# Eight-core decoder trunk: value matmuls half a unit later, output weights loaded one piece per head, TensorE transposes in the last cross head

## What was changed

Three things. The two halves of the value matmuls of a unit stand half a unit later in TensorE's order: the first behind the third lane's scores instead of the first's, the second at the unit's end. The first ten pieces of the output weights are asked for one a head, in the fifth unit of heads 2 to 11, instead of all before the first unit; in the last head four pieces are asked for a unit later, and the second group of mid results three units later. In the last head alone the weights are transposed by TensorE through two PSUM banks (16 blocks of 128 by 128 a unit, 10 on the diagonal), and ScalarE copies them to SBUF in four copies a unit, in place of the DMA transposes.

```diff
--- before.py
+++ after.py
@@ -981,8 +981,31 @@
                                                  in1=P[ps][:, 512 - w:512], op=ALU.subtract),
                   R=[("Pb", ps)], W=[("Ab", as_)])
 
+        TB = [(PT[:, :], "PT"), (PS[6][:, :].bitcast(BF16), ("ps", 6))]
+
+        def trans_pe(k, pr):
+            if not 0 <= k < NUN or units[k][0] < NH_B - 1:
+                return
+            h, gq, sb_, diag, ws = lanes(k)
+            tbuf, tkey = TB[pr]
+            at = k % NAT
+            todo = [(jj, i) for jj in range(2) for i in range(4) if not diag or i >= 2 * pr + jj]
+            for x, (jj, i) in enumerate(todo):
+                j = 2 * pr + jj
+                as_ = (k * 4 + i) % NA
+                kb.op("pe", lambda: P_.transpose(out=tbuf[:, jj * 512 + i * 128:jj * 512 + (i + 1) * 128],
+                                                 in_=A[as_][:, j * 128:(j + 1) * 128], identity=IDB),
+                      R=[("Ab", as_), "IDB"], W=[tkey], inc=(x == len(todo) - 1))
+            for jj in range(2):
+                j = 2 * pr + jj
+                i0 = j if diag else 0
+                kb.op("act", lambda: A_.copy(out=AT[at][:, j, i0 * 128:512], in_=tbuf[:, jj * 512 + i0 * 128:(jj + 1) * 512]),
+                      R=[tkey], W=[("AT", at, i) for i in range(i0, 4)])
+
         def trans(k, i):
             h, gq, sb_, diag, ws = lanes(k)
+            if h == NH_B - 1:
+                return
             n = k * 4 + i
             as_, w, at = n % NA, ws[i], k % NAT
             kb.dmat(f"tr{as_}", AT[at][:, 0:w // 128, i * 128:(i + 1) * 128], A[as_][:, 0:w], R=[("Ab", as_)],
@@ -1049,8 +1072,6 @@
         opleft[0] = 0
 
         need(0)
-        for i in range(10):
-            ld_wob(i)
         lastph = [False]
         for k in range(NUN + 2):
             opB.pool_add = True
@@ -1062,12 +1083,16 @@
                 stop_h = min(h + 1, NH_B - 1)
                 pos = k % 10
                 quota = 65 * (pos + 1) // 10 - 65 * pos // 10
+                if pos == 4 and 2 <= h < 12:
+                    ld_wob(h - 2)
                 if h == NH_B - 1:
+                    if pos == 1:
+                        for i in range(12, 16):
+                            ld_wob(i)
+                    if pos == 3:
+                        pre_load(1)
                     if pos == 0:
                         pre_load(0)
-                        for i in range(12, 16):
-                            ld_wob(i)
-                        pre_load(1)
                         opB.load_ln()
                         opB.ldx(0)
                         lastph[0] = True
@@ -1089,14 +1114,13 @@
             if k < NUN:
                 front_mm(k, 0)
                 scan(k, 0)
-            if 0 <= k - 2 < NUN:
-                av(k - 2, 0)
             fill(0)
             if k < NUN:
                 front_mm(k, 1)
                 scan(k, 1)
                 sub(k, 0)
                 trans(k, 0)
+            trans_pe(k - 1, 0)
             fill(1)
             if k < NUN:
                 front_mm(k, 2)
@@ -1104,15 +1128,19 @@
                 sub(k, 1)
                 trans(k, 1)
             if 0 <= k - 2 < NUN:
-                av(k - 2, 1)
+                av(k - 2, 0)
             fill(2)
             if k < NUN:
                 front_mm(k, 3)
                 scan(k, 3)
+            trans_pe(k - 1, 1)
+            if k < NUN:
                 sub(k, 2)
                 trans(k, 2)
                 sub(k, 3)
                 trans(k, 3)
+            if 0 <= k - 2 < NUN:
+                av(k - 2, 1)
             fill(3)
         opB.banks = [4, 5, 0, 1, 2, 6]
         opB.pool_add = False
```

## The program it belongs to

```python
kv = jnp.einsum("bsd,de->bse", x, kv_w)                      # shared K and V
u = jnp.einsum("bsd,de->bse", x, w_in)                       # queries and SiLU gate
q, z = jnp.split(u, [W_B], axis=-1)
...
z = jnp.einsum("bhtd,bhsd->bhts", qb, kp) * scale            # scores of a query block
log_1mb = jnp.where(mask, jax.nn.log_sigmoid(-z), 0.0)
between = lax.cumsum(log_1mb, axis=3, reverse=True) - log_1mb
a = jnp.where(mask, jnp.exp(jax.nn.log_sigmoid(z) + between), 0.0)
outs.append(jnp.einsum("bhts,bhsd->bhtd", a, vp))
...
y = jnp.einsum("bse,ed->bsd", att * jax.nn.silu(z), w_out)
return _layernorm(ALPHA * x + y, ln_g, ln_b)
```

## Where the time went without the edit

| | before |
|---|---|
| median time | 2978.41 us |
| profiled execution: time / span of its slowest core | 2981.32 / 2979.9 us |
| TensorE matmul, busy | 2627.3 us (88%) |
| VectorE, busy | 1922.9 us (65%) |
| ScalarE, busy | 1086.2 us (36%) |
| DMA transposes asked for | 720, median 2.5 us to landing |
| value matmuls L999: TensorE idle before them / ended by a DMA | 204.3 / 158.7 us |

### Profiler output for the unedited kernel

The page is one execution under the profiler, slowest core; times in us unless marked ns, Lnnn a source line. Parts: engine busy times, 40 slices in busy tenths (PEclk is TensorE's granted clock), DMA queues, the critical chain, the costliest instruction groups (busy, mean ns, idle before and its releaser), DMA issues.

```text
span 2979.9 us, 47994 instructions; the slowest of 8 cores (2954.4 to 2979.9 us)
## 1 busy us (share of the span) xinstructions
PE 2627.3 (88%) x13428; PEld 1274.1 (43%) x13691; DVE 1922.9 (65%) x3211; ACT 1086.2 (36%) x2323; POOL 430.3 (14%) x444
## 2 busy tenths in 40 slices
PE   6899999999999999986988888988888888926897
PEld 3455555555556644432333333333333333312343
DVE  3455555555554456615888778777788887847676
ACT  1344444444445533322333333333333333312111
POOL 1001000100001033320111101000111110012343
PEclk9999999999999999998999999999999999968998
DMA  9603223232023188756554545554455554473463
GB/s 141 117 10 66 51 45 59 52 66 52 10 52 69 52 229 227 203 102 121 86 96 83 94 82 98 89 96 80 82 94 89 94 95 88 79 194 64 134 194 128
DMA packets 434899, 288.03 MB, mean 97 GB/s; under 512 B 374864, under 2 KB 399312, under 8 KB 430032
## 3 DMA queue, kind: packets, MB, share of 16 engines
q1 hardware_dynamic: 414048, 183.15, 27.4%
q0 software_dynamic: 20592, 101.79, 19.9%
HBM read 239.00 MB, written 50.07 MB: 97 GB/s over the span
## 4 chain that ended last, share of the span: by engine, by line
PE 55%; DVE 14%; issue 13%; DMA 8%; ACT 4%; SPq 4%; DVEq 1%; POOL 0%; ACTq 0%; another core or an unknown queue 0%; POOLq 0%
PE PS L872 14%; PE PS L322 14%; PE PS L583 10%; PE PS L468 7%; DMA M<-M 6%; DVE M L972 5%; PE PS L600 5%; SPq L133 3%; DVE M L980 3%; DVE M L487 2%; PE PS L999 2%; ACT M L953 2%; PE PS L950 1%; DVE M L1008 1%; ACT M L479 1%
## 5 line engine op out<-in xcount | busy, mean ns | idle before, releaser
L872 PE MATMUL PS<-M 128*128 128x512 bf16 x4010 | 992.7, 386 | 40.8 <-DMA M<-M 2.8
L972 DVE TENSOR_TENSOR_SCAN M<-M 128x513 f32<-128x513 f32 (+3 forms) x640 | 760.9, 1191 | 321.9 <-ACT M L953 310.9
L872 PEld LDWEIGHTS PS<-M 128*128 128x128 bf16 x4096 | 387.5, 99 | 569.0 <-issue 192.7
L953 ACT ACTIVATE M<-PS 128x512 f32<-128x512 f32 (+3 forms) x640 | 337.5, 534 | 600.0 <-PE PS L950 467.9
L583 PE MATMUL PS<-M 128*128 128x512 bf16 x1969 | 475.9, 381 | 14.1 <-ACT M L603 9.4
L322 PE MATMUL PS<-M 128*128 128x512 bf16 x2005 | 455.3, 384 | 25.7 <-DVE M L328 13.0
L980 DVE TENSOR_TENSOR M<-M 128x512 bf16<-128x512 f32 (+3 forms) x640 | 372.6, 602 | 38.1 <-DMA M<-M 38.0
L999 PE MATMUL PS<-M 128*128 128x512 bf16 (+3 forms) x626 | 172.6, 356 | 204.3 <-DMA M<-M 158.7
L322 PEld LDWEIGHTS PS<-M 128*128 128x128 bf16 x2048 | 200.7, 99 | 274.0 <-issue 43.6
L583 PEld LDWEIGHTS PS<-M 128*128 128x128 bf16 x2048 | 189.5, 98 | 216.7 <-issue 17.4
L468 PE MATMUL PS<-M 128*128 128x512 bf16 x989 | 240.7, 387 | 29.4 <-DMA M<-a_qk 16.4
(11 more groups left out here) (113 smaller groups left out, 1967.0 us busy)
## 6 DMA issues: line engine op xcount, KB each, us to landing
M<-b_wp POOLq DMA_DIRECT2D x64, 512.0 KB, 5.9
y<-M SPq DMA_DIRECT2D x58, 512.0 KB, 3.2
M<-a_g POOLq DMA_DIRECT2D x8, 2048.0 KB, 17.2
M<-x SPq DMA_DIRECT2D x32, 512.0 KB, 4.8
M<-M SPq DMA_TRANSPOSE x720, 2.5
M<-y SPq DMA_DIRECT2D x20, 512.0 KB, 4.9
M<-xT POOLq DMA_DIRECT2D x8, 1024.0 KB, 11.8
M<-a_qk POOLq DMA_DIRECT2D x16, 512.0 KB, 8.7
```

The source lines that it names most:

```text
L872: kb.op("pe", lambda: P_.matmul(PS[bank][:, :], lhsT=WR[w][:, c, :], rhs=XTv[:, tb, c, :], start=(c == 0), stop=(c == KC - 1)), R=[("WR", ...
L953: kb.op("act", lambda: A_.activation(out=U[us][:, 512 - w:512], in_=PS[zb][:, 0:w], func=AF.Sigmoid, scale=-scale), R=[("ps", zb)], W=[("U ...
L972: kb.op("dve", lambda: V.tensor_tensor_scan(out=rev(P[ps], 512 - w, 513), data0=rev(U[us], 512 - w, 513), data1=d1, initial=init, op0=ALU. ...
```

## A guess before measuring

The prediction took TensorE, working in order, to wait longest for the value matmuls' transposed weights. From 2978 us it took 25 (start), 65 (last head) and 25 (between), giving about 2863 us, range 2815 to 2905.

## Measured

The edit saved 5.6% of the run time.

The changed kernel takes 0.9437 of the time of the kernel before (95% interval 0.9393 to 0.948): 2803.52 and 2812.8 us against 2972.48 to 2978.41 us, so about 2808 us and 168 us faster.

The account below looks back on a forecast made before the run.

Parts of the forecast that it names:

- Half a unit removes half of the transposes' waits in ordinary heads, net -25 us: Ordinary heads: 4 us more for transposes removes half of some 60 us of TensorE's waits; net -25 us.
- the hole at the start: Before the first value matmuls: a 29.24 us DMA wait while ten weight pieces move, mostly gone once spread; -25 us.
- VectorE and the queue of transposes then limit: Ordinary heads: with half the waits removed, VectorE, at 67 of 80 us, and the queue of transposes limit further gain.
- Each weight piece delays transposes of its head by up to 3 us: Heads 2 to 11: each spread weight piece delays its head's transposes by up to 3 us (29.24 over ten).
- The last head falls to 95 to 105 us, -65 us: Last head, about 165 us: TensorE transposes avoid the bulk loads; ten units of about 8.5 us plus some waiting; -65 us.
- Only some 20 us are left if the loads still hold the last head and the spread pieces cost 3 us each: Strongest way to no gain: last head waits about 50 us for loads, ten heads lose 3 us each; 2958 us.
- The tail behind the last head stays: Behind the last head: no gain, TensorE being full there.

## Afterwards

### Why the prediction was wrong

The direction was right, but the time, about 2808 us, fell below the range of 2815 to 2905 around a forecast of 2863 us. The main cause of the gain is one part of the change: the value matmuls half a unit later, which took away nearly all the time for which TensorE stood in front of them (112.5 of 1200 us before, 0.4 of 1040 with this part alone). Alone it brought the kernel to 0.9476 of the time of before; the other two parts (output weights loaded one piece a head, TensorE transposes in the last head) without it brought it to 0.9845. Two errors of opposite sign partly cancelled: on the slowest core heads 0 to 14 (the ordinary ones) gave 151.4 us, 101 more than forecast, and the last head 26.2 us, 39 less.

- **Half a unit removes half of the transposes' waits in ordinary heads, net -25 us: this step failed.** Together with the hole at the start (-25 us for TensorE's long wait before the first value matmuls) the prediction had 50 us for heads 0 to 14; they gave 151.4 us. Three things were wrong in it. First, only the waits put down to a DMA were counted, some 60 us (72.6 from 1400 to 2600 us). TensorE's idle time in front of the value matmuls was 112.5 of 1200 us, because waits for the gate multiply (21.3 us) and other VectorE work (17.5 us) stood at the same place and went with the same move: 16.2 of 1040 us were left, and 0.4 with the move alone. Second, half was guessed where the move removed nearly all. Time for the transposes does most of it: with value matmuls a whole unit later at their old places no DMA wait was left in ordinary heads, but 44.3 us of waits for the gate multiply, and the kernel took 0.9547 of the time of before. In the median of the cores heads 0 to 14 gave 154 us: 22 with the rest of the change alone, 83 more with that whole unit, and 48 more with the new place. That the new place helps because it gives the gate multiply another stretch of projections to hide behind fits the 44.3 us, but no run shows it by itself. Third, each gap was charged only for itself; with the gaps the granted clock also dipped (0.94 in one stretch of 80 us before, 1.00 in most after), and the projections' matmuls fell from 385 to 379 ns in the mean. As an estimate per head, 6.7 us of idle time (112.5/1200 of 84 us less 16.2/1040 of 75), 256 times 6 ns and the hole's 20.4 us over 15 heads make 9.6 of the measured 10.1 us.
- **VectorE and the queue of transposes then limit: false.** VectorE rose from 67 to 73 of 80 us, TensorE from 70 to 78, and transposes landed in 2.5 us in the median as before. VectorE's busy share of 84% was an effect of the shared waits, not a bound.
- **Each weight piece delays transposes of its head by up to 3 us: too much.** With the value matmuls later and DMA transposes throughout, heads 0 to 14 took 1146.6 us with the ten pieces in a bunch and 1132.8 with one a head (medians of the cores). The stretch from the first scores to the first value matmul became 22 us shorter, so the ten pieces gave back an estimated 8 us, under 1 us each. With the last head's loads moved too, the new load order was worth about 19 us in all (0.9412 against 0.9476 of the time of before).
- **The last head falls to 95 to 105 us, -65 us: mis-sized, 148.1 us and -26.2 us.** The sum took TensorE as the bound and VectorE as "nearly as long", with no room for the output projection's share of VectorE's work. Without the output projection's pieces the last head took 95.8 us, near the forecast. With them it took 52 us more: VectorE is busy 35 us longer, with their sums and statistics and because its scans and differences slow (1494 for 1274 ns, 1079 for 673) while GpSimd works on the layer norm, and it stands idle 18 us longer. A hole of 17.5 us also stays, for the last DMA transposes of head 14 run beside the bulk loads and hold the buffers that VectorE wants. TensorE transposes are worth some 9 us there: with DMA transposes the last head took 156.2 us instead of 147.5 in the median of the cores, which the time of the slowest core (2808.05 to 2815.08 against 2803.52 and 2812.8 us) hardly shows. No row stood behind the 0.1 to 0.15 us of one TensorE transpose; after the change eight in a row fill 0.45 us of the chain, 0.06 us each.
- **Only some 20 us are left if the loads still hold the last head and the spread pieces cost 3 us each: the sum does not come out.** By the prediction's own terms, 115 us less 50 for the loads and 30 for the pieces leave at least 35 us, 2943 us or less. It did not come to that.
- **The tail behind the last head stays: right**, 190.2 and 189.6 us.

### What to carry to other kernels

In an in-order engine, look for the instruction at which its idle time gathers and sum all the idle time there, whatever it is put down to. Moving the consumer later removed nearly all of those waits at once here, and the engines that were idle with it became busier too, so their busy shares of before were no bound. More time for the slow step is not always enough: a whole unit later at the old place left 44.3 us of waits for another engine. Before filling a stretch with another stage's work, count that work on every engine that it uses: here the pieces put into the last head made it 52 us longer and the tail 49 us shorter. And a part that is worth less than the scatter of the whole time can still be read from its own stretch, on every core.

### What the runs showed of the hardware

- TensorE's granted clock fell to 0.50, the lower of its two levels (1.2 GHz), where it stood nearly empty (1.89 us busy of 20, with the later value matmuls alone), and was 1.00 (2.4 GHz) in the stretches in which it was kept fed (77.5 us of 80, 39.8 of 40). The Trainium skill's "TensorE: Matmul & The Clock Gate" (Part 1: The HAM clock gate) says that activity releases a default throttle; the rows agree.
- Waits of a few us in otherwise full heads cost some of the clock as well. Before the change, in the stretch of 80 us with 0.94, it was 0.50 in the 4 us behind a wait of 4.75 us and 0.57 in those behind one of 3.33 us, and 1.00 in most of the rest.
- DMA transposes beside bulk loads were slow: the median landing of all is 2.5 us, but those asked for from 1320 to 1365 us before the change, beside the ten weight pieces (DMA share 1.1), took 9.8 to 29.2 us, and the longest after the change, beside the last head's loads (1.05), 17.5 us.
- GpSimd's elementwise work on wide tiles lengthened VectorE's differences of 128 by 512 from 0.67 to 2.76 us where they overlapped; VectorE's instructions with one input in SBUF kept their 0.69 us.
